# Another assignment of PSUM banks in the delta-rule stage of a hybrid decoder layer

**Trace summary.** How to read it: one execution, slowest core, us unless ns; L and a number is a source line. 1 busy time by engine, 2 the same in 40 slices (tenths; PEclk the granted TensorE clock), 3 DMA queues, 4 the chain that set the end, 5 groups by cost and what they waited for, 6 DMA issues and landing times.

```text
span 1703.6 us, 23307 instructions
## 1 busy us (share of the span) xinstructions
PE 1625.1 (95%) x7940; PEld 1184.8 (70%) x7940; DVE 1328.4 (78%) x1142; ACT 1031.6 (61%) x894; POOL 600.7 (35%) x386
## 2 busy tenths in 40 slices
PE   6999989999998999999999999999999999999993
PEld 5687867788656667777777777777777777777772
DVE  4489634543357899999989999999998999989993
ACT  4344234422136677777777777777777777777773
POOL 5534231122233122343344433434334343343430
PEclk9999858999998999999999999999999999999997
DMA  5322010201146999999999999999999999999994
GB/s 181 101 85 75 3 23 1 89 12 51 34 174 239 337 393 384 371 388 375 379 372 377 379 373 378 379 371 386 371 381 376 372 381 374 380 371 377 381 364 132
DMA packets 145839, 467.10 MB, mean 274 GB/s; under 512 B 20566, under 2 KB 34044, under 8 KB 145724
## 3 DMA queue, kind: packets, MB, share of 16 engines
q1 hardware_dynamic: 135980, 437.36, 68.1%
q0 software_dynamic: 9664, 28.53, 7.1%
q10 hardware_dynamic: 144, 0.52, 0.1%
HBM read 443.67 MB, written 22.71 MB: 274 GB/s over the span
## 4 chain that ended last, share of the span: by engine, by line
PE 83%; DVE 8%; DMA 3%; issue 3%; ACT 2%; POOL 1%; SPq 0%; DVEq 0%; POOLq 0%; ACTq 0%
PE banks L1616 20%; PE banks L1618 20%; PE banks L1617 19%; PE banks L1561 3%; PE banks L1285 2%; PE banks L1286 2%; PE banks L1287 2%; DMA slots<-in_expert_w_dram 2%; PE banks L1625 2%; PE banks L1447 1%; DVE lo L1929 1%; PE banks L1645 1%; PE banks L1611 1%; PE banks L1457 1%; PE banks L1337 1%
## 5 line engine op out<-in xcount | busy, mean ns | idle before, releaser
L1929 DVE TENSOR_TENSOR lo<-slots,hi 128x2048 fp32r<-128x2048 f32 x384 | 862.9, 2286 | 52.8 <-PE banks L1618 46.8
L1076 ACT CAST hi<-slots 128x2048 fp32r<-128x2048 f32 x384 | 734.0, 1912 | 243.1 <-DMA slots<-in_expert_w_dram 135.7
L1616 PE MATMUL banks<-lo,x_hi 128*96 128x512 f32 x1024 | 407.2, 398 | 0.0
L1618 PE MATMUL banks<-hi,x_lo 128*96 128x512 f32 x1024 | 403.3, 394 | 0.0
L1617 PE MATMUL banks<-hi,x_hi 128*96 128x512 f32 x1024 | 402.3, 393 | 0.0
L880 POOL DMA_INDIRECT x_sum<-hT,idy x32 | 92.0, 2875 | 462.6 <-ACT hT L1163 448.5
L905 POOL COPY idx_all<-ovf_pair 96x2 int32 x28 | 162.5, 5802 | 157.4 <-DMA ovf_pair<-slot_tokens,ovf_col 157.4
L1618 PEld LDWEIGHTS banks<-hi,x_lo 128*96 128x96 f32 x1024 | 165.6, 162 | 72.0
L1617 PEld LDWEIGHTS banks<-hi,x_hi 128*96 128x96 f32 x1024 | 166.0, 162 | 67.4
L1616 PEld LDWEIGHTS banks<-lo,x_hi 128*96 128x96 f32 x1024 | 165.7, 162 | 66.6
L1616 PE MATMUL banks<-lo,a_hi 128*96 128x512 f32 x512 | 202.3, 395 | 5.4 <-DVE a_lo L2102 4.1
(11 more groups left out here) (380 smaller groups left out, 1997.4 us busy)
## 6 DMA issues: line engine op xcount, KB each, us to landing
slots<-in_expert_w_dram SPq DMA_DIRECT2D x384, 1024.0 KB, 12.0
slots<-in_w_in_dram SPq DMA_DIRECT2D x13, 1024.0 KB, 5.3
xs<-in_x_dram SPq DMA_DIRECT2D x8, 512.0 KB, 5.7
slots<-in_w_out_dram SPq DMA_DIRECT2D x2, 2048.0 KB, 8.4
x_sum<-xs SPq DMA_DIRECT2D x4, 512.0 KB, 13.7
h_rows<-slots SPq DMA_DIRECT2D x4, 512.0 KB, 2.6
xs<-x_sum SPq DMA_DIRECT2D x4, 512.0 KB, 5.5
x_sum<-xs POOLq DMA_DIRECT2D x3, 512.0 KB, 9.8
```

The costliest lines, as they stand in the source:

```text
L1076: nc.scalar.copy(w_hi[n % HI][:, :, :], raw[r]).then_inc(hi_ready, 1)
L1616: nc.tensor.matmul(out, x_h, w_l, start=first, stop=False)
L1618: return nc.tensor.matmul(out, x_l, w_h, start=False, stop=last)
L1929: tensor_tensor(w_lo[n % LO][:, :, :], raw[n % RAW], w_hi[n % HI][:, :, :], ALU.subtract).then_inc(lo_ready, 1)
```

**Old kernel.**

- median of 3 runs: 1705.99 us (1705.38 to 1706.16)
- profiled execution, its own time: 1705.38 us
- its span: 1703.6 us, mean granted TensorE clock 0.967
- TensorE matmul busy: 1625.1 us (95%)
- VectorE, ScalarE busy: 1328.4 us (78%), 1031.6 us (61%)
- chain that ended last: PE 83%, DVE 8%, DMA 3%, issue 3%, ACT 2%
- 341 to 384 us: PE 39.49, DVE 17.26, ACT 10.14 us busy, granted clock 1.00
- 384 to 426 us: PE 38.81, DVE 14.36, ACT 11.22 us busy, granted clock 1.00

**Computes.**

```python
def step(S, inp):
    r_t, w_t, k_t, v_t, kk_t, a_t = inp
    s_kk = jnp.einsum('bhvk,bhk->bhv', S, kk_t)
    S = (S * w_t[:, :, None, :]
         - s_kk[..., None] * (kk_t * a_t)[:, :, None, :]
         + v_t[..., None] * k_t[:, :, None, :])
    return S, jnp.einsum('bhvk,bhk->bhv', S, r_t)
...
for l in range(DEPTH):
    h = rms_norm(x, attn_norm_g[l])
    u = h @ w_in[l]
    y_rwkv = rwkv7_group(u[..., :RWKV_IN], ...)     # 8 heads, the step above, then a norm per head
    y_fox = fox_group(u[..., RWKV_IN:], ...)        # 8 heads of attention
    x = x + jnp.concatenate([y_rwkv, y_fox], axis=-1) @ w_out[l]
    x = x + moe_ffn(rms_norm(x, ffn_norm_g[l]), ...)   # top 4 of 32 experts
return rms_norm(x, final_norm_g)
```

**Patch.** The inversion of chunks 2 and 3 gets three banks each (0 to 2 and 3 to 5) in place of two (0, 1 and 2, 3). The twelve preparation stages of chunks 0, 1 and 2, which alternated between banks 4 and 5, move to bank 6, which holds U, state and yT too. The stages, their order and their arithmetic stay.

```diff
-        nth_of = {0: 0, 1: 0, "r": 0, "L": 0, "p": 0}
+        nth_of = {0: 0, 1: 0, "r": 0, "L": 0}
...
             elif kind in ("X0", "P", "X", "XT"):
-                put(st, 2 * (tt % 2) + nth_of[tt % 2] % 2)
+                put(st, 3 * (tt % 2) + nth_of[tt % 2] % 3)
                 nth_of[tt % 2] += 1
             elif kind == "Yfrom":
                 put(("Y", tt), 7)
-            elif kind in ("U", "state", "yT"):
+            elif kind in ("U", "state", "yT") or kind in ("vt", "bt", "kt", "at", "KAR", "BR", "MV", "W") and tt < 3:
                 put(st, 6)
-            elif kind in ("vt", "bt", "kt", "at", "KAR", "BR", "MV", "W") and tt < 3:
-                put(st, 4 + nth_of["p"] % 2)
-                nth_of["p"] += 1
             elif kind not in ("Y", "x0"):
                 put(st, nth_of["r"] % 6)
                 nth_of["r"] += 1
```

**Predicted.** TensorE was taken to bound the changed stage, busy for 78.3 of 85 us. Terms: KAR pairs 5.4, transposes 1.6 and 3.0, MV and W 0.7, sum 10.7 us; predicted 1716.5 us, range 1711.5 to 1720.0.

**After the run.** Change in run time: +0.94%.

| | before | changed |
|---|---|---|
| median | 1706.08 us (1705.38 to 1708.0, 4 runs) | 1721.74 us (1720.51 to 1723.6, 4 runs) |
| ratio | | 1.0094 (95% interval 1.0082 to 1.0105) |
| profiled execution | 1705.38 us | 1719.23 us |
| span, granted TensorE clock | 1703.6 us, 0.967 | 1717.5 us, 0.966 |
| first X0 of chunk 2 to the first transpose of h2 | 335.38 to 468.25: 132.87 us | 332.34 to 481.21: 148.87 us |

The kernel is 15.7 us slower. The changed stretch alone is 16.00 us longer; what lies behind it takes 0.9 us more. The program ahead of it is the same in both, and this execution of the changed kernel reached the stretch 3.0 us earlier; so the two spans differ by 13.9 us.

The account below looks back on a forecast made before the run.

Parts of the forecast that it names:

- MV beside W: In chunk 2, MV and W stand side by side in the shared bank: 0.7 us more.
- The third inversion bank gains nothing: In the inversion, P, XT and X stages already wait for the eviction of the stage they read: gain nothing.
- A pair of neighbouring KAR stages loses its overlap and gains a wait: Middle KAR pair in each of three chunks: 2.9 us instead of 1.1, so 1.8 us each, 5.4 us.
- An eviction that has an inversion stage of 1.16 us behind it is hidden: In bank 6, an inversion stage of 1.16 us between two preparation stages hides the eviction (VectorE 0.69 us, ScalarE 0.59 us).
- The transposes: Four per chunk can't hide ScalarE's eviction: 1.6 us in chunk 0, 1.5 us each in chunks 1 and 2.
- The step that failed: Chunks 1 and 2: bt also waits for output normalization; two short stages and two eviction tails, 1.5 us each; no clock term.
- All of it reaches the end: TensorE's work behind the changed stage starts 10.7 us later, with no start time set from elsewhere, so all of it counts.
- the strongest counter-case: Waits fall into slack ahead of the normalizations (2.78 us) and the order resettles: only 2 us left, 1708 us.

**Why the prediction was right in its direction and too low in its size.**

**What costs the time.** The main cause is that preparation stages that follow each other on TensorE now write one bank, so each waits for the eviction of the one ahead, and what could overlap or run ahead of a wait no longer does. In the traces this makes 11.5 of the 16.0 us by which the changed stretch, from the first X0 of chunk 2 to the transposes ahead of the experts, is longer (132.87 us before, 148.87 after): 5.7 us by three KAR pairs, 5.1 by the transposes vt to at, 0.75 by MV beside W. With the preparation in a single bank of its own and nothing else changed, the stretch took the same 148.87 us and the kernel 1719.9 us. With vt, kt, the KAR, BR and MV stages in one bank, and another bank for bt, at, W and the second of two neighbouring KAR stages, it took 1707.5 us beside 1706.6 us, a ratio of 1.0004 (0.9982 to 1.0025). The other 4.5 us are TensorE's clock.

**The third inversion bank gains nothing: right.** With the inversion back on two banks each and the rest of the change kept, the kernel took 1721.4 us and TensorE's waits were the same to the tenth of a microsecond.

**A pair of neighbouring KAR stages loses its overlap and gains a wait, 1.8 us each: right.** Before, eight matmuls on opposite halves of the partitions took 1.14 us; after, four take 1.13 us, TensorE stands for 0.78 us until VectorE's 0.69 us eviction has ended, and the other four take 1.13 us. Each of the three pairs cost 1.9 us, 5.7 in all where 5.4 were forecast; with the preparation in one bank except the second stage of each pair and W, the rows of the KAR stages were back to 10.7 us from 12.6. In chunk 1 the pair is the third and fourth KAR, not the middle ones as the forecast had it, at the same price. The Trainium skill states in "TensorEngine Tiling (Array Packing)", Gotcha 1: PSUM Pressure, that "Different row tiles cannot access same PSUM bank simultaneously". By that rule the overlap needs two banks, wait or no wait; the traces agree as far as they go, 1.14 us for eight matmuls into two banks and never two such groups at once into one, but no run here took the wait away and left the bank.

**An eviction that has an inversion stage of 1.16 us behind it is hidden: right.** 0.69 us of VectorE or 0.59 us of ScalarE fit into the stage between; the run named above with 1707.5 us has no wait for a KAR, BR or MV.

**The transposes: right in kind, too low.** Forecast were 1.6 us in chunk 0 and 1.5 in chunks 1 and 2 each. Chunk 0 cost 2.1 us: the transposes go 1.33 us apart, which is 0.66 us of TensorE and 0.59 us of ScalarE with the hand-overs, and the X0 stage of 0.60 us between two of them doesn't cover that. Without the clock's share chunks 1 and 2 cost 1.6 and 1.3 us (worked out from that pace); of this 0.9 and 1.3 us are stages that moved behind the wait. MV beside W cost 0.75 us for 0.7. All bank terms together are 11.5 us where 10.7 were forecast, and 10.7 us on the 1706.0 us of before are 1716.7 us, not 1716.5.

**The step that failed: the clock was not in the sum.** The forecast added waits to work at the full clock of 1.00 that the kernel before shows in this stage. It took the wait at the transposes of chunks 1 and 2, whose evictions stand behind the output normalization in ScalarE's order, only as a place where two short stages queue up. In the changed kernel TensorE stands there for 3.65 us, and behind it the granted clock was 0.66 over 5 us; transposes took 1.06 to 1.12 us, not 0.60. The first sixteen output products, behind a stand of 1.69 us that both kernels have, took 8.06 us, not 7.03, at a granted clock of 0.83. In the traces that is 1.15 us in chunk 1, 1.68 in chunk 2 and 1.68 at the output products, 4.5 us in all. With the 0.8 us by which the bank terms were too low it is about the distance from 1716.5 us to the measured 1721.7; the bank terms alone would have stayed below the 1720.0 us at which the range ended. With just bt put into the bank of vt in chunks 1 and 2 the kernel took 1712.8 us beside 1706.9, and of 7.4 us more in the stretch 5.2 were the clock, in windows of 5 us at 0.54 and 0.52. The Trainium skill names such a drop in "TensorE: Matmul & The Clock Gate", Part 1: The HAM clock gate: the array's clock goes to half, 1.2 GHz, when TensorE has been idle. The trace agrees in that each of these falls came behind a stand of TensorE; but the kernel before stood for 2.78 us and kept its clock of 1.00.

**What stays open.** Whether the change made the falls likelier is not settled. They came in all five traces with the stand of 3.65 us, in two of the three with the old stand of 2.78 us, and in five of all eight behind the stand of 1.69 us that no change touched; of the eight only the trace of the kernel before has none in this stretch. So 1.7 of the 4.5 us arose where nothing changed, and part of the rest may be the luck of that one profile, and the median of the kernel before may already hold some of it; the waits are in every trace. With only the KAR pairs on one bank the clock stayed at half for some 30 us in the profiled execution, and the kernel took 1722.4 us where its waits explain 1712. All eight executions (1715.9 to 1730.1 us) lie above that, so this small edit costs as much as the whole change; why the clock falls so far there and not in the changed kernel, which has the same pairs, isn't known.

**All of it reaches the end: right.** From the first transpose of h2 to the end the span takes 1236.3 us after and 1235.4 before. The strongest counter-case, that the waits vanish in slack ahead of the normalizations, did not come: the wait there grew from 2.78 to 3.65 us and two stages moved behind it.

**What to carry to other kernels.**

Count PSUM banks by neighbours in TensorE's order, not by stages: a single bank is enough where a stage clearly longer than an eviction stands between two uses (here 1.1 us against 0.69; with 0.60 us against 0.59, TensorE still waited for 0.24 us), and each pair of direct neighbours without a second bank costs about an eviction (0.7 to 0.8 us here), plus the overlap where the two would have run side by side. A third bank for a chain of dependent stages, each of which waits for the eviction of the one it reads anyway, bought nothing here. Where TensorE already stands for some microseconds in a stage, put a term for its clock into the range, even if the one profile at hand shows 1.00.

**What the runs showed of the hardware.**

The granted clock fell behind a stand of TensorE of 2.78 us in two kernels (0.68 over the 5 us behind it in one of them) and not in the kernel before, with the same stand (1.00). Behind one of 1.69 us it fell in five traces of eight. Once it stayed at 0.50 from 370 to 400 us while TensorE was busy for 4.2 to 5.0 of every 5 us. The kernel before and the one with hidden evictions had times of 1701.8 to 1716.7 us and 1702.0 to 1716.2 us, a spread nearly as wide as the effect of the whole change, with mean clocks of 0.961 to 0.970; only the stage's timeline told the waits from the clock.
